# Eight projection tiles placed between the steps of six attention pairs, the sample's row by one-column matmuls, the value bias added after the weighing

## The chip, the cores and the metric

The kernel runs on the 8 cores of one Trainium2 chip; each core computes a part of the prompt (256 own tokens) and one sample. The metric is the device time in microseconds of the slowest core, the median of several runs. All arithmetic is f32; the large products are made of three matmuls on a value split into a high part (fp32r) and the rest.

## What the kernel must compute

One inference step of a mixer layer, for a prompt of 2,048 tokens and for 8 samples of one token. Cut to what matters here:

```
h = RMSNorm(x) * (1 + scale(c)) + shift(c);  z = h @ w_in      # pu pg dq dk dv dg ch cb cc cg sq sk sv sg
A  pool of pu over windows 2/4/8/16, minus pu, per group times w_pool, times pool_scale
B  dilated attention on dq, dk, dv: 6 heads x 64, (128,1) (512,4) (2048,16) mixed, ALiBi
C  cb * conv3(cc * ch)
D  window attention on sq, sk, sv: 4 query heads, 2 kv heads, window 128, per-head sinks, ALiBi
y = concat(A, B, C, D) * silu(pg, dg, cg, sg)
x <- x + gate(c) * (y @ w_out);   out = RMSNorm(x) * final_g
```

The new K and V rows, the last pooling and convolution rows and the same for each sample's cache are outputs too.

## The kernel before

Values first: `w_ada` gives scale, shift and gate, the tokens are normalised and transposed, and dv and sv are projected into DRAM (`v_dram`). Then the other columns of `w_in` are taken as 26 tiles of 128 (`PROJ`). Each tile's 512 KB of weights comes by a DMA of SP into one of two `w_raw` buffers (`raw_load`), ScalarE (ACT) casts it to `w_hi` (`raw_high`, L1019), VectorE (DVE) takes the rest into `w_lo` (`raw_low`, L1275), and the buffer is free for the next but one. `w_hi` and `w_lo` are rings of three. TensorE (PE) then makes the tile's column groups (`project`, L658 to L660: 24 matmuls each). A dk tile has 4 groups, an sk, pu, ch or cc tile 2, the others 1. The groups use PSUM banks 0 and 1 in turn, and ACT or DVE empties them (`evac`) after DVE has put the tile's shift column into `zb` (L1327). Steps of the sample's own attention (`decode`) stand between the tiles from pu1 on. Once the last dk tile is done, POOL issues 13 DMAs that load V from `v_dram` (L593), adds the value bias `vb` to all of it (L616, L618), and stores the K and V outputs (L622).

The attention has 10 pairs of units: 6 dilated ones, 4 of the window. A pair takes a slot: PE makes the scores (L803), DVE the logits (L1444), ACT the exponentials (L1103), PE turns them (L817), ACT copies them to `p_t` (L1118), PE weighs the values (L842, L844 or L834 to L837), DVE normalises (L1462), PE turns the result (L857), DVE gates it (L1474, L1478). `scores(0)` stands between the last projection tiles.

During the slots the nine parts k of `w_out` come through the same two `w_raw` buffers. DVE scales each by the gate (`scale_out`, L1285), ACT and DVE split it, and POOL makes the sample's row of the output from the raw part: L650 multiplies it by the column of y, L653 adds it to `s_acc`. A buffer is free once POOL and DVE have both used it (`ys_added`, `wo_scaled`). At the end (`last_slots`) PE makes the output products, `out_part(b, n, k0, k1)`, of four accumulators (b, n) of 128 tokens by 512 columns, and two products with a column of ones for the sample's row (L919); DVE and ACT finish the sample's row and the two blocks of tokens: residual, squares, root, scale.

The order on each engine is that of the program text; every wait is on a semaphore.

## Time and profile before

| what | value |
|---|---|
| median of 3 runs | 411.03 us (407.69 to 412.83) |
| the profiled execution: own time (its span; nothing else of it is given) | 408.5 us |
| spans of its 8 cores | 396.2 to 408.5 us |
| PE busy, instructions | 358.5 us (88%), 2372 |
| DVE, ACT, POOL busy | 179.8, 141.0, 94.1 us |
| chain that ended last | PE 68%, DMA 19%, DVE 8% |
| last matmul ends | about 402 us |

The span runs from a core's first to its last instruction, and the rows are those of the slowest core (core 3). PE busy counts overlapping matmuls once and says nothing about the clock: PEclk is the granted share of 2.4 GHz, so 0.50 is 1.2 GHz, and a stretch at 0.50 needs twice the time for the same matmuls. The stages are: values up to about 122 us, projections up to 288 us, slots up to about 376 us with output products among the last, the rest of the output products up to 402 us, and the end.

### The profile page before, as it was taken

How to read it: one execution, taken by the hardware profiler on the slowest of the kernel's cores; microseconds unless marked ns; L12 is line 12 of the kernel's file. 1: busy time of each engine (PE TensorE's matmuls, PEld its weight loads, DVE VectorE, ACT ScalarE, POOL GpSimd, SP SyncE). 2: the span in 40 equal slices, each digit the busy share in tenths (PEclk: the TensorE clock that was granted, in tenths of full speed). 3: DMA queues.
4: the chain of work that ended last, by engine and by line, in shares of the span. 5: the costliest groups of instructions: out<-in, count | busy, mean ns of one | idle time of the engine just before them, and what ended most of it. 6: DMA issues, size and time to landing. Idle time of an engine off the chain costs nothing.

```text
span 408.5 us, 5849 instructions; the slowest of 8 cores (396.2 to 408.5 us)
## 1 busy us (share of the span) xinstructions
PE 358.5 (88%) x2372; PEld 300.4 (74%) x2372; DVE 179.8 (44%) x324; ACT 141.0 (35%) x249; POOL 94.1 (23%) x66
## 2 busy tenths in 40 slices
PE   1156989999999999999896959989999798989993
PEld 0005977577589799999895859779888687877682
DVE  2146543722211414023567535564464667571434
ACT  1226552241220322133331154225457457460132
POOL 0005010010010200070796000100219557760000
PEclk9999999999999999998796989999999689566998
DMA  7994898719820422079326933462011311500002
GB/s 205 263 284 185 247 288 220 246 52 285 327 93 0 126 114 99 5 197 321 110 100 73 171 124 133 77 110 97 2 53 53 104 53 53 207 2 0 0 2 103
DMA packets 18371, 52.91 MB, mean 130 GB/s; under 512 B 2711, under 2 KB 3000, under 8 KB 18214
## 3 DMA queue, kind: packets, MB, share of 16 engines
q1 hardware_dynamic: 15544, 43.88, 36.7%
q0 software_dynamic: 2800, 8.65, 7.8%
q8 instruction: 19, 0.31, 0.4%
q14 instruction: 8, 0.07, 0.0%
HBM read 47.97 MB, written 4.57 MB: 129 GB/s over the span
## 4 chain that ended last, share of the span: by engine, by line
PE 68%; DMA 19%; DVE 8%; issue 2%; ACT 2%; SPq 0%; DVEq 0%; ACTq 0%
PE psum L658 15%; PE psum L659 14%; PE psum L660 14%; DMA ada<-w_ada 8%; DMA w_raw<-w_tiles 6%; PE psum L803 5%; PE psum L842 5%; PE psum L817 4%; DMA g_bc<-norm_g 3%; DMA x_in<-x_rows 2%; PE psum L675 2%; DVE w_lo L1275 1%; PE psum L704 1%; PE psum L691 1%; DVE lg L1444 1%
## 5 line engine op out<-in xcount | busy, mean ns | idle before, releaser
L658 PE MATMUL psum<-h_hi_b,w_hi 128*128 128x260 f32 (+3 forms) x288 | 89.0, 309 | 10.1 <-DVE z_c L1365 4.6
L659 PE MATMUL psum<-h_lo_b,w_hi 128*128 128x260 f32 (+3 forms) x288 | 88.1, 306 | 0.0
L660 PE MATMUL psum<-h_hi_b,w_lo 128*128 128x260 f32 (+3 forms) x288 | 87.8, 305 | 0.0
L658 PEld LDWEIGHTS psum<-h_hi_b,w_hi 128*128 128x128 f32 x288 | 58.1, 202 | 12.3 <-DVE w_lo L1275 6.8
L659 PEld LDWEIGHTS psum<-h_lo_b,w_hi 128*128 128x128 f32 x288 | 58.4, 203 | 0.0
L660 PEld LDWEIGHTS psum<-h_hi_b,w_lo 128*128 128x128 f32 x288 | 58.3, 202 | 0.0
L1275 DVE TENSOR_TENSOR w_lo<-w_raw,w_hi 128x1024 fp32r<-128x1024 f32 x26 | 34.1, 1314 | 49.2 <-ACT w_hi L1019 46.2
L1019 ACT CAST w_hi<-w_raw 128x1024 fp32r<-128x1024 f32 x26 | 27.1, 1047 | 37.5 <-DMA w_raw<-w_tiles 19.6
L650 POOL TENSOR_SCALAR w_raw<-w_raw,y_t 128x1024 f32<-128x1024 f32 x8 | 24.4, 3051 | 30.5 <-DVE wo L1285 30.5
L675 PE MATMUL psum<-ada,c_silu 128*32 128x512 f32 x96 | 15.8, 754 | 11.8 <-DMA ada<-w_ada 11.8
L571 POOL DMA_DIRECT2D v_dram<-v_stage x11 | 6.2, 566 | 76.7 <-ACT v_stage L1029 76.7
L842 PE MATMUL psum<-v,p_t 128*128 128x64 f32 x168 | 21.6, 284 | 2.5 <-DVE o_nat L1462 2.5
L842 PEld LDWEIGHTS psum<-v,p_t 128*128 128x128 f32 x168 | 21.2, 204 | 2.7 <-issue 2.7
L1462 DVE TENSOR_SCALAR o_nat<-psum,stats 128x64 f32<-128x64 f32 x20 | 5.7, 284 | 38.1 <-PE psum L837 22.9
L1118 ACT COPY p_t<-psum 128x1024 f32<-128x1024 f32 x12 | 12.1, 1012 | 26.3 <-PE psum L817 26.3
L984 ACT ACTIVATE gate_bc<-x_in 128x1024 f32<-128x1024 f32 (+1 forms) x11 | 11.6, 1059 | 26.5 <-DMA x_in<-x_rows 26.5
L616 POOL TENSOR_TENSOR v<-v,vb 128x1920 f32<-128x1920 f32 (+2 forms) x3 | 17.3, 5781 | 15.2 <-DMA dec_vn<-v_dram 15.2
L817 PE MATMUL psum<-consts,lg 128*128 128x128 f32 (+1 forms) x128 | 20.3, 302 | 0.0
L658 PE MATMUL psum<-wv_hi,h_hi_b 128*128 128x512 f32 (+1 forms) x48 | 20.1, 419 | 0.0
L1103 ACT ACTIVATE lg<-lg,stats 128x1024 f32<-128x1024 f32 (+1 forms) x20 | 19.0, 951 | 1.7 <-DVE stats L1444 1.7
L653 POOL TENSOR_TENSOR s_acc<-s_acc,w_raw 128x1024 f32<-128x1024 f32 x8 | 18.8, 2356 | 0.7
L659 PE MATMUL psum<-wv_lo,h_hi_b 128*128 128x512 f32 (+1 forms) x48 | 19.0, 395 | 0.0
(237 smaller groups left out, 672.4 us busy)
## 6 DMA issues: line engine op xcount, KB each, us to landing
w_raw<-w_tiles SPq DMA_DIRECT2D x26, 512.0 KB, 4.9
ada<-w_ada SPq DMA_DIRECT2D x12, 1024.0 KB, 10.3
x_in<-x_rows SPq DMA_DIRECT2D x10, 512.0 KB, 8.5
w_raw<-w_out SPq DMA_DIRECT2D x9, 512.0 KB, 3.4
w_raw<-w_v SPq DMA_DIRECT2D x4, 512.0 KB, 11.4
consts<-const SPq DMA_DIRECT2D x1, 1947.0 KB, 14.1
v<-v_dram POOLq DMA_DIRECT2D x4, 384.0 KB, 7.9
v<-v_dram POOLq DMA_DIRECT2D x1, 1536.0 KB, 14.0
```

Source lines behind the costliest of these rows:

```text
L650: nc.gpsimd.tensor_scalar(w_raw[r % 2][:], w_raw[r % 2][:], y, None, ALU.mult).then_inc(ys_weighed, 1)
L653: nc.gpsimd.tensor_tensor(s_acc[:], s_acc[:], w_raw[r % 2][:], ALU.add).then_inc(ys_added, 1)
L658: pe.matmul(out, hi, mhi, start=start, stop=False)
L659: pe.matmul(out, hi, mlo, start=False, stop=False)
L660: return pe.matmul(out, lo, mhi, start=False, stop=stop)
L675: m = pe.matmul(psum[32 * c:32 * c + 32, b, :], c_silu[:, 4 * r + c, :], ada[n % 2][:, c, :], start=(r == 0), stop=(r == 1))
L803: m = pe.matmul(psum[r0:r1, b, at:at + k_.shape[-1]], q_, k_, start=True, stop=True)
L817: m = pe.transpose(psum[0:w, 4 + x // 512, x % 512:x % 512 + P], lg[s % 3][:, x:x + w], ident)
L842: pe.matmul(out, pt[:, P * x:P * x + P], v, start=(x == 0), stop=False)
L1019: nc.scalar.copy(dst, raw).then_inc(raw_hi, 1)
L1103: nc.scalar.activation(lg[s % 3][:, 0:u.width], lg[s % 3][:, 0:u.width], ACT.Exp, scale=-1.0, bias=stats[:, c:c + 1], accum_out=stats[:, c ...
L1275: dve.tensor_tensor(dst, raw, hi.bitcast(F32), ALU.subtract).then_inc(raw_split, 1)
```

## The change

The tiles are taken in another order: dk and sk first, then fourteen tiles of one group, and the last eight (pu, ch, cc, cb, from index `MIX` = 18 on) are no longer projected ahead of the attention. Their 14 groups and the two pool maps stand in slots 1 to 5 by the table `MIXED`: before the turn of the first unit, before and after the turn of the second. They use one PSUM bank (7) and a ring of two. Evacuations, casts, subtractions, the convolution and the pool sums follow in the slots of ACT and DVE. `scores(0)` comes after tile 17, behind all early tiles.

The value bias is left out of the dilated V. DVE adds it where it normalises (`copy_o`); POOL adds it to the window V at once and to the own dilated V rows after the last dilated weighing, before they are stored.

The parts of `w_out` begin in slot 6 (`SCALED`). The sample's row is made on PE: for each part, eight matmuls take 128 columns of the raw part as the stationary operand and y's column as the moving one (`sample_parts`); DVE adds the 8 columns up (`add_rows`), and eight transposes of one column make it a row (`sample_out`). The output products of three accumulators go part by part into slots 7 to 10 (`out_early`), those of the fourth behind the slots.

```diff
 PROJ = tuple((s[:2], int(s[2])) for s in
-             "dk0 dq0 dk1 dq1 dk2 dq2 sk0 sq0 sq1 pu0 pg0 pu1 pg1 ch0 dg0 ch1 cg0 cc0 cg1 cc1 dg1 dg2 sg0 sg1 cb0 cb1".split())
+             ("dk0 dk1 dk2 sk0 dq0 dq1 dq2 sq0 sq1 dg0 dg1 dg2 sg0 sg1 cg0 cg1 pg0 pg1 "
+             "pu0 pu1 ch0 cc0 ch1 cc1 cb0 cb1").split())
...
-FIRST_DEC = PROJ.index(("pu", 1))
-POOL_AT = PROJ.index(("dg", 2))
+MIX = PROJ.index(("pu", 0))
+FIRST_DEC = PROJ.index(("sq", 0))
...
+def ring(t):
+    return t % 3 if t < MIX else (t - MIX) % 2
+def ring_before(t):
+    return t - 3 if t < MIX + 2 else t - 2
...
+            if t >= NT - 2:
+                m = t - NT + 2
+                groups.append(("pool", NT + m, 0, OWN + 1))
             for g0, g1 in cuts:
                 groups.append((name, t, g0, g1))
-            if t == POOL_AT:
-                groups += [("pool", NT + m, 0, OWN + 1) for m in range(2)]
         of_tile = {t: [n for n, g in enumerate(groups) if g[0] != "v" and g[1] == t] for t in range(NT + 2)}
         assert all(of_tile.values())
+
+        first_mixed = of_tile[MIX][0]
+
+        def group_bank(n):
+
+            return n % 2 if n < first_mixed else 7
...
+        MIXED = {1: ((a_(0),), (b_(0),), (a_(1),)),
+                 2: ((b_(1),), (a_(2),), (b_(2),)),
+                 3: ((a_(3),), (b_(3),), (a_(4),)),
+                 4: ((b_(4),), (a_(5),), (b_(5),)),
+                 5: ((pools[0],), (a_(6),), (pools[1], a_(7)))}
+        SCALED = {PDIL: (0, 1), PDIL + 1: (2, 3), PDIL + 2: (4,), PDIL + 3: (5, 6), PDIL + 4: (7, 8)}
+        OUT_BANK = {(0, 0): 1, (0, 1): 3, (1, 0): 7, (1, 1): 0}
+
+        def scaled(j):
+
+            return SCALED.get(j, ())
+
+        def turned_bank(j):
+
+            return 7 if j < PDIL - 1 else 5
...
-                    sp.wait_ge(ys_added, r - 2 - 4 - NT + 1)
+                    sp.wait_ge(row_mm, r - 2 - 4 - NT + 1)
...
-            for t, n, c in ((v1[:], 5, slice(0, 384)), (v4[:].rearrange("p e b c -> p (e b) c"), 4, slice(0, 384)),
-                            (v16[:], 8, slice(0, 384)), (svt[:, 0:5, :], 5, slice(384, 512))):
-                nc.gpsimd.tensor_tensor(t, t, vb[:, c].unsqueeze(1).broadcast_to([P, n, c.stop - c.start]), ALU.add).then_inc(
-                    v_shifted, 1)
+            nc.gpsimd.tensor_tensor(svt[:, 0:5, :], svt[:, 0:5, :], vb[:, 384:512].unsqueeze(1).broadcast_to([P, 5, P]),
+                                    ALU.add).then_inc(v_shifted, 1)
...
-                y = y_t[:, k, OWN:OWN + 1]
-                if k == 0:
-                    nc.gpsimd.tensor_scalar(s_acc[:], w_raw[r % 2][:], y, None, ALU.mult).then_inc(ys_added, 1)
-                else:
-                    pool.wait_ge(wo_scaled, k + 1)
-                    nc.gpsimd.tensor_scalar(w_raw[r % 2][:], w_raw[r % 2][:], y, None, ALU.mult).then_inc(ys_weighed, 1)
-                    pool.wait_ge(ys_weighed, k)
-                    pool.wait_ge(ys_added, k)
-                    nc.gpsimd.tensor_tensor(s_acc[:], s_acc[:], w_raw[r % 2][:], ALU.add).then_inc(ys_added, 1)
+            def own_values():
+
+                pool.wait_ge(pv_done, NDIL)
+                own = v1[:, 3:5, :]
+                nc.gpsimd.tensor_tensor(own, own, vb[:, 0:384].unsqueeze(1).broadcast_to([P, 2, 384]), ALU.add).then_inc(
+                    v_shifted, 1)
+                pool.wait_ge(v_shifted, 3)
+                store(a["dv_own"].rearrange("(b q) c -> q b c", q=P), own)
+
+            own_values()
...
+                if n == of_tile[t][0]:
+                    split_done(pe, 4 + t)
+                if n < first_mixed:
                     emptied(pe, n - 2)
-                    hi, lo = h_cols(1, c0, c1), h_cols(0, c0, c1)
-                    for k in range(KD):
-                        mm = three(bank(n % 2, c1 - c0), w_hi[t % 3][:, k, :], w_lo[t % 3][:, k, :],
-                                   hi[:, k, :], lo[:, k, :], k == 0, k == KD - 1)
-                    mm.then_inc(group_done, 1)
-
-            def pool_map():
-
-                pe.wait_ge(diff_ready, 1)
-                for m in range(2):
-                    n = of_tile[NT + m][0]
-                    emptied(pe, n - 2)
-                    pe.matmul(bank(n % 2, OWN + 1), pool_w[:, m, :], sum_a[:, m, 8:9 + OWN], start=True, stop=True).then_inc(
-                        group_done, 1)
+                elif n == first_mixed:
+                    pe.wait_ge(dec_dve, 5)
+                else:
+                    emptied(pe, n - 1)
+                hi, lo = h_cols(1, c0, c1), h_cols(0, c0, c1)
+                for k in range(KD):
+                    mm = three(bank(group_bank(n), c1 - c0), w_hi[ring(t)][:, k, :], w_lo[ring(t)][:, k, :],
+                               hi[:, k, :], lo[:, k, :], k == 0, k == KD - 1)
+                mm.then_inc(group_done, 1)
+
+            def mixed(j, part):
+
+                if j in MIXED:
+                    if part == 0 and j > 2:
+                        pe.wait_ge(ot_copied, j - 2)
+                    for n in MIXED[j][part]:
+                        project_group(n)
...
+            def out_early(k):
+
+                split_done(pe, RAWS - Y + k)
+                if k == 0:
+                    pe.wait_ge(ot_copied, PDIL - 1)
+                for x, first in enumerate((0, 4, 7, 8)):
+                    if k == first:
+                        pe.wait_ge(y_split, x + 1)
+                for b, n in ((0, 0), (0, 1), (1, 0)):
+                    out_part(b, n, k)
+
+            def sample_parts(j):
+
+                for k in scaled(j):
+                    r = 4 + NT + k
+                    pe.wait_ge(raw_loaded[r % 2], 16 * (r // 2 + 1))
+                    if k == 0:
+                        pe.wait_ge(ys_ready, 1)
+                        pe.wait_ge(pt_copied, NDIL)
+                    elif k == scaled(j)[0]:
+                        pe.wait_ge(ot_copied, j - 1)
+                    for c in range(KD):
+                        at = KD * (k % 2) + c
+                        m = pe.matmul(psum[:, 5, at:at + 1], w_raw[r % 2][:, P * c:P * c + P], y_t[:, k, OWN:OWN + 1],
+                                      start=True, stop=True)
+                    m.then_inc(row_mm, 1)
+
             def sample_out():
 
-                pe.wait_ge(ys_added, Y)
-                pe.wait_ge(pt_copied, NU)
-                for n in range(2):
-                    m = pe.matmul(psum[0:1, 4 + n, :], consts[:, C_ONE:C_ONE + 1], s_acc[:, 512 * n:512 * n + 512],
-                                  start=True, stop=True)
+                pe.wait_ge(ot_copied, NPAIR)
+                for c in range(KD):
+                    m = pe.transpose(psum[0:1, 4 + c // 4, P * (c % 4):P * (c % 4) + P], small[:, c:c + 1], ident)
                 m.then_inc(ys_mm, 1)
...
                 scores(j)
+                sample_parts(j - 1)
+                mixed(j, 0)
                 if j > 1:
                     turn_probs(2 * j - 2)
                 weigh(2 * j - 3)
+                mixed(j, 1)
+                if j > PDIL:
+                    out_early({1: 0, 2: 1, 3: 3, 4: 5}[j - PDIL])
                 turn_probs(2 * j - 1)
+                mixed(j, 2)
+                if j > PDIL + 1:
+                    out_early({2: 2, 3: 4, 4: 6}[j - PDIL])
                 weigh(2 * j - 2)
                 turn_out(j - 2)
...
-                if t == POOL_AT:
-                    pool_map()
                 if FIRST_DEC < t:
                     decode(t - FIRST_DEC)
-                if t == EARLY_AT:
-                    scores(0)
-            for j in range(1, NPAIR):
+            scores(0)
+            for j in range(1, NPAIR + 1):
                 slot(j)
-            last_slots()
+            pe.wait_ge(x_ready, NU)
+            for k in range(4):
+                out_part(1, 1, k)
+            sample_parts(NPAIR)
+            weigh(NU - 1)
+            for k in range(4, 7):
+                out_part(1, 1, k)
+            turn_out(NPAIR - 1)
+            out_early(7)
+            out_part(1, 1, 7)
+            sample_out()
+            out_early(8)
+            out_part(1, 1, 8)
...
+                if u.swa:
+                    dve.tensor_scalar(dst, src, w, None, ALU.mult).then_inc(o_copied, 1)
+                else:
+                    dve.scalar_tensor_tensor(dst, src, w, vb[:, 64 * u.head:64 * u.head + 64], ALU.mult, ALU.add).then_inc(
+                        o_copied, 1)
...
+            def add_rows(j):
+
+                for k in scaled(j):
+                    if k == scaled(j)[0]:
+                        dve.wait_ge(row_mm, scaled(j)[-1] + 1)
+                    src, acc = psum[:, 5, KD * (k % 2):KD * (k % 2) + KD], small[:, 0:KD]
+                    if k == 0:
+                        dve.tensor_copy(acc, src).then_inc(row_added, 1)
+                    else:
+                        dve.wait_ge(row_added, k)
+                        dve.tensor_tensor(acc, acc, src, ALU.add).then_inc(row_added, 1)
...
                 logits(2 * j)
+                mixed(j, 0)
+                if j == 3:
+                    pool_sums(0)
+                add_rows(j - 1)
+                for k in scaled(j - 1):
+                    raw_low(4 + NT + k)
                 logits(2 * j + 1)
                 copy_o(2 * j - 3)
+                if j == PDIL - 1:
+                    short_conv(1)
+                    gate_conv()
+                mixed(j, 1)
+                if j == 3:
+                    pool_sums(1)
+                if j == 4:
+                    pool_sums(2)
+                if j == PDIL + 1:
+                    split_low(0)
+                mixed(j, 2)
                 copy_o(2 * j - 2)
+                if j == PDIL - 2:
+                    short_conv(0)
+                if j == PDIL - 1:
+                    branches_ready()
                 gate_o(j - 2)
-                for k in range(Y):
-                    if scale_slot(k) == j - 2:
-                        raw_low(4 + NT + k)
-                for k in range(Y):
-                    if scale_slot(k) == j:
-                        scale_out(k)
+                for k in scaled(j):
+                    scale_out(k)
...
+            slot(NPAIR + 1)
+            gated(NPAIR)
+            split_low(3)
             dve.wait_ge(end_loaded, 16 * 3)
             dve.wait_ge(ys_mm, 1)
             for n in range(2):
                 sample_half(n)
-            slot(NPAIR + 1)
-            gated(NPAIR)
             add_squares(0, 1, 40, 44)
```

PE in the second window slot. Names: `consts,lg` are turns of probabilities, `svt,p_t` weighings, `sk,q` scores, `consts,o_nat` the turned result, `wo_*,y_*` output products, `y_t,w_raw` the sample's row. Before:

```order
L803 MATMUL psum<-sk,q 128x256 [waits x_ready]
L803 MATMUL psum<-sk,q 128x256
L803 MATMUL psum<-sk,q 128x56 x2
L803 MATMUL psum<-sk,q 128x136 x2
L817 MATMUL psum<-consts,lg_116 128x128 [waits pt_copied,p_ready]
L817 MATMUL psum<-consts,lg_116 128x128 x2
L817 MATMUL psum<-consts,lg_116 64x128
L834 MATMUL psum<-svt,p_t_97 128x64 [waits o_copied,pt_copied]
```

Now, with the numbers left out (the last rows are the first of nine output products):

```order
L844 MATMUL psum<-sk,q 128x256 [waits x_ready]
L844 MATMUL psum<-sk,q 128x256
L844 MATMUL psum<-sk,q 128x56 x2
L844 MATMUL psum<-sk,q 128x136 x2
L981 MATMUL psum<-y_t,w_raw_63 128x1 [waits ot_copied,raw_loaded0]
L981 MATMUL psum<-y_t,w_raw_63 128x1 x7
L981 MATMUL psum<-y_t,w_raw_64 128x1 [waits raw_loaded1]
L981 MATMUL psum<-y_t,w_raw_64 128x1 x7
L858 MATMUL psum<-consts,lg_116 128x128 [waits pt_copied,p_ready]
L858 MATMUL psum<-consts,lg_116 128x128 x2
L858 MATMUL psum<-consts,lg_116 64x128
L877 MATMUL psum<-svt,p_t_97 128x64 [waits o_copied,pt_copied]
```

Sixteen one-column matmuls now stand between the scores and the first turn of the slot, and output products between the steps behind them.

DVE in the first slot that uses output products (slot 7), as it is now: between the logits of its two units stand the sums of the sample's row and two subtractions.

```order
L1517 ISA lg_116,stats<-psum,consts,neg_sink 128x448 [waits pt_done,s_done]
L1517 ISA stats 128x1
L1624 COPY small<-psum 128x8 [waits row_mm]
L1627 TENSOR_TENSOR small<-small,psum 128x8 [waits row_added]
L1348 TENSOR_TENSOR wo_lo_124<-wo_123,wo_hi_122 128x1024 [waits raw_hi]
L1348 TENSOR_TENSOR wo_lo_127<-wo_126,wo_hi_125 128x1024 [waits raw_hi]
L1517 ISA lg_114,stats<-psum,consts,neg_sink 128x448 [waits pt_done,s_done]
L1517 ISA stats 128x1
L1530 RECIPROCAL stats<-stats 128x1 [waits p_ready]
L1539 SCALAR_TENSOR_TENSOR o_nat_119<-psum,stats,vb 128x64 [waits ot_done,pv_done,dve_link]
L1600 TENSOR_TENSOR y_lo<-y_t,y_hi 128x4x256 [waits y_hi_ready]
```

Before, the logits of a slot followed one another and the subtraction came behind them; the split of y that the first output product needs is now the last of the row.

DVE at the end. Before (`r_s` is the sample's row, `resid` the tokens'):

```order
L1606 TENSOR_TENSOR r_s<-psum,gate_s 1x512 [waits ys_mm,end_loaded]
L1607 TENSOR_TENSOR r_s<-r_s,x_s 1x512 [waits dve_link]
L1606 TENSOR_TENSOR r_s<-psum,gate_s 1x512
L1607 TENSOR_TENSOR r_s<-r_s,x_s 1x512 [waits dve_link]
L1456 TENSOR_TENSOR stats<-stats 128x1 [waits p_ready]
L1457 RECIPROCAL stats<-stats 128x1 [waits dve_link]
L1462 TENSOR_SCALAR o_nat_119<-psum,stats 128x64 [waits ot_done,pv_done,dve_link]
L1474 TENSOR_TENSOR y_t<-psum,gates 128x128 [waits ot_done]
L1611 TENSOR_TENSOR small<-small 1x1 [waits ot_copied,sq_done]
L1523 TENSOR_TENSOR y_lo<-y_t,y_hi 128x256 [waits y_hi_ready]
```

Now:

```order
L1529 TENSOR_TENSOR stats<-stats 128x1 [waits p_ready]
L1530 RECIPROCAL stats<-stats 128x1 [waits dve_link]
L1537 TENSOR_SCALAR o_nat_119<-psum,stats 128x64 [waits ot_done,pv_done,dve_link]
L1551 TENSOR_TENSOR y_t<-psum,gates 128x128 [waits ot_done]
L1600 TENSOR_TENSOR y_lo<-y_t,y_hi 128x256 [waits ot_copied,y_hi_ready]
L1715 TENSOR_TENSOR r_s<-psum,gate_s 1x512 [waits ys_mm,end_loaded]
L1716 TENSOR_TENSOR r_s<-r_s,x_s 1x512 [waits dve_link]
L1715 TENSOR_TENSOR r_s<-psum,gate_s 1x512
L1716 TENSOR_TENSOR r_s<-r_s,x_s 1x512 [waits dve_link]
L1720 TENSOR_TENSOR small<-small 1x1 [waits sq_done]
L1725 RECIPROCAL small<-small 1x1 [waits fstd_ready]
L1726 SCALAR_TENSOR_TENSOR r_s<-r_s,small,final_g 1x1024 [waits dve_link]
```

The sample's four operations stood ahead of the last unit's normalisation and now stand behind the last split, right ahead of the tokens' residuals.

## Rows read from the trace of the kernel before

**Rows 1.** Span and mean granted clock of the fastest core.
```profile
core 7: 396.2 us, clock 0.942
```
**Rows 2.** Stretches, their length, busy time by engine (PE, PEld, DVE, ACT, POOL), clock, DMA.
```profile
173.00:280.00 107.00, 95.24 (x678) 88.93 (x676) 52.88 (x103) 33.65 (x59) 33.85 (x27) 0.91 0.58 139
280.00:320.00 40.00, 37.42 (x427) 31.77 (x427) 22.40 (x49) 23.43 (x33) 16.75 (x6) 0.99 0.18 54
320.00:357.00 37.00, 35.72 (x280) 31.00 (x280) 22.48 (x48) 18.54 (x40) 22.10 (x10) 0.73 0.29 99
357.00:376.00 19.00, 16.62 (x68) 13.40 (x68) 10.18 (x23) 6.60 (x16) 7.23 (x3) 0.64 0.01 3
376.00:402.00 26.00, 25.91 (x119) 19.59 (x117) 10.87 (x23) 7.03 (x18) 0.00 (x0) 1.00 0.02 8
```
**Rows 3.** Two single phases of the clock, same columns.
```profile
180.50:197.00 16.50, 16.44 (x116) 16.22 (x114) 3.66 (x7) 4.86 (x8) 1.27 (x3) 0.81 0.90 284
320.00:329.60 9.60, 9.60 (x67) 7.87 (x68) 5.31 (x7) 1.71 (x3) 4.15 (x3) 0.50 0.18 57
```
**Rows 4.** PE's waits in 280:376: in total, times, longest.
```profile
PE psum L842 <- DVE o_nat L1462: 2.5, 1, 2.5
```
**Rows 5.** Chain of waits, a dilated slot: start, us, what.
```profile
302.91 2.46 PE psum L803 x35
305.37 1.02 PE psum L817 x8
306.39 1.51 PE psum L842 x14
307.91 0.25 PE psum L844 x8
```
**Rows 6.** Chain of waits: a projection matmul, an output matmul, the sample's products.
```profile
276.59 0.12 PE psum L660
...
383.32 1.81 PE psum L919 x4
...
388.55 0.24 PE psum L660
```
**Rows 7.** Groups, cast, subtraction, logits: count, busy us, mean ns, idle before.
```profile
L1019 ACT CAST w_hi<-w_raw 128x1024 fp32r<-128x1024 f32 x26 | 27.1, 1047 | 37.5 <-DMA w_raw<-w_tiles 19.6
L1275 DVE TENSOR_TENSOR w_lo<-w_raw,w_hi 128x1024 fp32r<-128x1024 f32 x26 | 34.1, 1314 | 49.2 <-ACT w_hi L1019 46.2 <-PE psum L660 2.9
L1444 DVE CUSTOM_DVE_ANT_0 lg<-psum,consts 128x1024 f32<-128x1024 f32 x12 | 14.3, 1220 | 7.1 <-PE psum L803 6.5 <-PE psum L817 0.6
```
**Rows 8.** PE's order of time: matmuls that move one column.
```profile
272.51 0.82 PE L895 MATMUL psum<-consts,dec_o 6*128 6x1 f32 x6
```
**Rows 9.** Weight loads (L514) issued in 172:200, in 216:232, in 244:258.
```profile
DMA to landing us min/median/max: 3.9/8.0/10.7
...
DMA to landing us min/median/max: 8.1/11.0/15.5
...
DMA to landing us min/median/max: 3.1/3.3/5.9
```
**Rows 10.** POOL's order of time: the first V loads, and what follows the last landing.
```profile
173.52 4.82 POOL L593 DMA_DIRECT2D v<-v_dram  x7 [35.04 <-PE psum L660]
...
197.01 17.27 POOL L616 TENSOR_TENSOR v<-v,vb 128x1920 f32<-128x1920 f32 x3 [15.24 <-DMA dec_vn<-v_dram]
```
**Rows 11.** ACT in order of time, the end.
```profile
388.71 1.28 ACT L1179 ACT_TABLE_LOAD   x1
```
**Rows 12.** DVE in order of time, the end.
```profile
387.25 0.68 DVE L1607 TENSOR_TENSOR r_s<-r_s,x_s 1x512 f32<-1x512 f32 x1
...
394.64 1.27 DVE L1617 SCALAR_TENSOR_TENSOR r_s<-r_s,small,final_g 1x1024 f32<-1x1024 f32 x1
396.38 1.39 DVE L1622 TENSOR_TENSOR resid<-psum,x_own 128x512 f32<-128x512 f32 x2 [0.46 <-PE psum L660]
...
401.95 0.69 DVE L1622 TENSOR_TENSOR resid<-psum,x_own 128x512 f32<-128x512 f32 x1 [1.24 <-PE psum L660]
```

More of the change, by code:

```diff
@@ L779, in scores @@
                     for n in range(2):
[L780 removed]
+                        emptied(pe, first_mixed - 1 - n)
                 parts = []
@@ L1139, in split_high, with mixed @@
                 nc.scalar.copy(y_hi[:, k, 0:OWN], y_t[:, k, 0:OWN]).then_inc(y_hi_ready, 1)
+            def mixed(j, part):
+                if j in MIXED:
+                    for n in MIXED[j][part]:
+                        t = groups[n][1]
+                        if by_act(n):
+                            evac(n)
+                        if n == of_tile[t][-1] and t + 2 < NT:
+                            raw_high(4 + t + 2)
             def slot(j):
@@ L1165, in _ @@
                     decode(t - FIRST_DEC)
-                if t == EARLY_AT:
-                    slot(0)
-            for j in range(1, NPAIR + 1):
+            for j in range(NPAIR + 1):
                 slot(j)
```

158 lines of the change are left out of this document (68 added, 90 removed).

## The prediction

> **What bounds the kernel now.** I read the clock of the page and of the cores first, then stretches, the waits, the chain, and single rows for prices. All rows are of core 3, the slowest; core 7 needs 12 us less for the same program with a higher mean clock [rows 1], so clock phases are worth several per cent. From 173 us on (the last dk tile is done) PE is busy in nearly all of each stretch [rows 2]: it is the bound, and what it loses is idle time and clock. Idle: 107.00 - 95.24 = 11.8 us in the projections; 2.6 + 1.3 + 2.4 = 6.2 us in 280:376. Clock, as length times (1 - PEclk): 107 x 0.09 = 9.6 us in the projections, of which 16.5 x 0.19 = 3.1 at 0.81 [rows 3]; 0.4 + 10.0 + 6.8 = 17.2 us in 280:376. A phase at half clock follows a wait: PE waits 2.5 us for `o_nat` just before 320 [rows 4], and 9.6 us at 0.50 follow [rows 3]. Together 44.8 us of loss can go. The last stretch of matmuls is full, at clock 1.00 [rows 2], and 6.6 us of DVE and ACT work follow.
>
> **The change, part by part.**
>
> *Projections among the slots.* A dilated slot is 2.46 us of scores, two turns of 1.02, two weighings of 1.51 + 0.25, and a last turn of a quarter: 8.3 us [rows 5]. The 14 groups are 24 matmuls each, 0.12 apart [rows 6], 2.9 us. Their matmuls move, none goes. A mixed slot becomes 8.3 + 3 x 2.9 = 17 us of PE work. In it DVE has two logits of 1.22 and one or two subtractions of 1.2 to 1.3 [rows 7], with evacuations of half a microsecond each: well under 17. Each group needs the bank emptied by the evacuation of the group before, and a turn of 1.02 us or more stands between them, which covers shift column and evacuation; I put slots 2 to 5 at no wait. If the cover failed, some 0.5 us at each of 14 places. What this and the spread output products can remove is the 6.2 + 17.2 = 23.4 us of idle time and clock in 280:376.
>
> *New waits there.* `scores(0)` now stands behind all early tiles, and the first turn needs both logits, 2 x 1.22 [rows 7]: 2.5 us of idle PE, formerly covered by two tiles. In slot 7 the first output product needs the split of y; ahead of it DVE waits for the 32 row matmuls, then does the sums, two subtractions (2 x 1.3), a window logit (estimated at 0.6, half a full one), a normalisation (three short operations, estimated at 0.6) and the split (1.2, L1275 for as many elements): 5.2 us, against a turn and a weighing of 2.3 on PE. That is 2.9 us of wait. Each is as long as the wait of [rows 4], which a half-clock phase followed; one of 9.6 us costs 4.8, none costs 0; I take 3 each. Sum 2.5 + 2.9 + 6 = 11.4 us, between 5.4 and 15.
>
> *The sample's row on PE.* 9 parts x 8 matmuls. A fp32 matmul is two instructions in the records: three `dec_o` products are the x6 of [rows 8]. So 144. The nearest price is the same form, one moved column with 128 stationary ones: 0.82 us for six, less the end of the last, about 0.11 each. The weighings agree: 1.51 / 14 = 0.108 with 64 columns moved, so the stationary side sets the pace [rows 5]. Lower end 0.25 / 8 = 0.031 (32 stationary columns), upper end 0.22 (half clock): 4.5 to 32 us. I take 0.11: 15.8 us, in slots 7 to 10 and behind them, where PE has no other wait that they could fill but the one above. The old products of 1.81 us go [rows 6]; eight transposes of 0.11 come. Net +14.9 us.
>
> *POOL.* It no longer multiplies and adds the parts, and no longer shifts dilated V. Buffers are then freed by the row matmuls. A part is issued after the previous slot's rows and lands in 3.3 us with quiet DMA [rows 9], before the slot ends. PE, not POOL, paced the end; I count nothing. The own V store goes behind the last dilated weighing, some 40 us ahead of its reader. Nothing.
>
> *Early tiles.* Fourteen tiles of 2.9 us of PE now stand in a row; before, tiles of 5.8 stood among them. A weight tile takes landing + cast 1.05 + subtraction 1.3 [rows 7], two buffers in turn: with a landing of 3.3, (3.3 + 2.4) / 2 = 2.9 us, just PE's pace. The V loads [rows 10] now start 6 us earlier; beside them landings take 8.0 and up to 10.7, beside the stores 11.0 and up to 15.5 [rows 9]. At 8.0 a tile takes 5.2 us, at 11.0 6.7. The loads last 23 us, from 173.5 to 197.0 [rows 10]; sk0 and three prepared tiles (7 + 9 us) cover most of it, and I find 4 us of idle PE at sq1. The stores then hit tiles of 2.9 us where they hit tiles of 5.8: 7 us of idle there. 11 us against 11.8 before, and clock phases as before: nothing, between -10 (loads keep pace, half of 21.4 gone) and +8 (every tile of the stores' 17 us at 6.7).
>
> *The end.* The sample's row is now finished behind the last split, 2.9 us (12 matmuls of 0.24 [rows 6]) before PE ends, and DVE takes it ahead of the tokens. From the end of its transposes: four operations to 2.8; squares and the 1.28 us table load [rows 11] to 4.9, since no other work of DVE lies beside them now; root, inverse and the 1.27 us product to 6.7; two residuals (1.39) and their squares to 9.0; the third residual and a product of 1.29 to 11.3; then, from the fourth residual on, what 401.95 to 408.5 is now, 6.6 [rows 12]: 17.9 us. PE ends at 2.9 of these, so 15.0 us follow where 6.6 do: +8.4. Nothing hides it.
>
> **Sum.** 408.5 + 14.9 - 23.4 + 11.4 + 0 + 8.4 = 419.8 us for the profiled execution. It is 2.5 us under the median of 411.03 and inside the runs' 407.69 to 412.83, so I do not add that: **420 us**, slower by 2.2%. The losses of 44.8 us would have to shrink to 16 for 2% faster: 408.5 - 44.8 + 14.9 + 8.4 = 387, and 16 more is 403.
>
> **The rivals.**
> A. *Cover is enough*: PE finds work at every point, the two new waits cost nothing (a logit and a split are done by the time), the clock stays up through the slots, and the denser row of early tiles loses half of before: 408.5 + 14.9 - 23.4 - 10.7 + 8.4 = **398 us**. For it: 280:320 at 0.99 shows that slots without fillers hold the clock while PE is fed [rows 2]. Against: the order of DVE in slot 7. It decides if no wait of PE over about 2 us is left behind the early tiles.
> B. *Half of that*: the slots run clean, the early tiles as before: 408.5 + 14.9 - 23.4 + 8.4 = **408 us**, up to 413 with one short clock phase.
> C. *A lower clock in the mixed stage.* In 180.5:197 PE is full with projection matmuls and is granted 0.81 [rows 3]. If that holds for 60 of the 85 us of slots 1 to 5, which are now as dense, 60 x 0.23 = 14 us come on top: **434 us**. Against: 280:320 was nearly full at 0.99. This is a rule of the Trainium skill (TensorE: Matmul & The Clock Gate, Seeing it yourself): once three cores of a die run dense matmuls, a limiter takes the die to 13/16 while the load lasts; by that rule the mixed stage would always run so. The trace agrees with it for 16.5 us, and not for the 107 us as a whole, whose mean is 0.91 [rows 2].
>
> **How the numbers follow.** Forecast case 0.40, with 414 to 428 as its own range; A 0.19, B 0.30, C 0.11. Faster by over 2% (under 402.8) is A: 0.19. Within 2%, about what a measurement can tell from no change, is B: 0.30. Slower (over 419.3) is the forecast and C: 0.51. The forecast stands close to that line, so these two run into each other. The range reaches from A's value to just under C's: **398 to 432 us**; it leaves out half of A and most of C.
>
> **What would show it.** Row matmuls 0.11 apart, some 16 us in sum (near 0.03: the term falls by 11 us). PE idle about 2.5 us before the first turn and 3 us before the first output product of slot 7, with 0.50 behind them. Landings of 8 us and more under the single-group tiles and PE waiting for `w_lo` by 11 us in sum. About 15 us from the last matmul to the end, beginning with `r_s`. Half clock in all of the window slots, a clock of 0.81 in the mixed ones, or evacuations that PE waits for at most groups would make it wrong upwards; a mixed stage and window slots without a wait, downwards.

## The result, with the profile after

The changed kernel takes 449.81 us in the median of five runs (444.82 to 452.85); the kernel before takes 411.03 in five (407.69 to 413.27). The ratio is 1.085, with a 95% interval of 1.075 to 1.096. I had forecast 420 us, a range of 398 to 432, and the side "slower". The side came; the time lies 18 us above the range. In three of the five runs of the changed kernel one die ran at a lower clock; the ratios here, and the times of r11, are of runs without that (444.82 and 447.05 us for the changed kernel).

The page of the slowest core: busy engines, and the granted clock in 40 slices (9 is 90% or more of full speed).

```profile
PE 374.2 (84%) x2520; PEld 317.1 (72%) x2520; DVE 171.9 (39%) x339; ACT 141.7 (32%) x243; POOL 32.6 (7%) x47
...
PEclk9996989999999999995979999999999765886895
```

The cores: span and mean granted clock.

```profile
core 7: 443.0 us, clock 0.906
die 0 (median of its cores): 433.8 us, clock 0.911
die 1 (median of its cores): 436.6 us, clock 0.909
```

The stretches of core 7, in the columns of [rows 2]: early tiles, first pair and mixed slots, slot 6, slots 7 to the last matmul, tail.

```profile
173.00:247.00 74.00, 57.65 (x403) 49.99 (x401) 23.05 (x48) 28.48 (x52) 9.94 (x15) 0.88 0.68 162
247.00:338.00 91.00, 85.77 (x841) 77.24 (x840) 42.92 (x111) 32.82 (x45) 1.40 (x2) 1.00 0.14 42
338.00:345.00 7.00, 7.00 (x76) 6.37 (x75) 2.47 (x10) 4.65 (x9) 0.00 (x0) 1.00 0.01 2
345.00:429.00 84.00, 79.89 (x419) 69.28 (x419) 38.50 (x80) 22.34 (x49) 2.53 (x2) 0.74 0.20 68
429.00:443.00 14.00, 0.00 (x0) 0.00 (x0) 7.09 (x13) 5.25 (x14) 0.00 (x0) 0.58 0.18 75
```

On this core the mixed stage is clean: 91 us at 1.00. (On six of the eight cores 3.4 us at 0.50 begin within 1.6 us behind its first wait, of 2.7 us.) The stretch behind it is not: PE is busy for 80 of 84 us, at a clock of 0.74. What PE does when that clock falls, in order of time (start, length, line, form, count; in brackets the idle time before and who ended it):

```profile
344.92 1.09 PE L844 MATMUL psum<-sk,q 64*128 64x256 f32 x12
345.94 3.83 PE L981 MATMUL psum<-y_t,w_raw 128*128 128x1 f32 x32
349.63 1.10 PE L858 MATMUL psum<-consts,lg 128*128 128x128 f32 x4
350.52 3.09 PE L885 MATMUL psum<-v,p_t 128*128 128x64 f32 x14
353.54 0.44 PE L887 MATMUL psum<-v,p_t 128*32 128x64 f32 x8
357.13 0.76 PE L687 MATMUL psum<-wo_hi,y_hi 128*128 128x512 f32 x1 [3.14 <-DVE y_lo L1600]
...
374.60 0.63 PE L687 MATMUL psum<-wo_hi,y_hi 128*128 128x512 f32 x1
...
378.11 0.39 PE L687 MATMUL psum<-wo_hi,y_hi 128*128 128x512 f32 x1
```

Two of its five phases of half clock (a phase is a stretch with one granted clock), and the sum of the five (same columns as above):

```profile
349.40:363.10 13.70, 10.56 (x48) 9.18 (x47) 6.38 (x11) 2.49 (x9) 2.53 (x2) 0.50 0.29 99
366.50:376.80 10.30, 10.30 (x41) 9.26 (x41) 4.64 (x14) 3.56 (x10) 0.00 (x0) 0.50 0.30 103
...
sum 44.50, PE 41.36 PEld 35.84 DVE 21.06 ACT 11.08 POOL 2.53; mean PE 8.27 PEld 7.17 DVE 4.21 ACT 2.22 POOL 0.51
```

The first phase begins at 349.4, at the end of the 32 row matmuls and 4.6 us ahead of the wait of 3.14 us that I had named as its cause. On core 1 each of the five phases begins in a block of row matmuls or within 1.2 us behind it (blocks 340.5 to 344.2, 357.8 to 361.5, 373.1 to 375.1, 386.2 to 390.6, 404.7 to 408.4; phases from 344.6, 361.7, 375.3, 389.0, 409.5), and so do all 40 of these phases on the eight cores. In the kernel before it is another thing that stands ahead of them: each of its 21 half-clock phases from `scores(0)` to the last matmul begins in a wait of 1.3 us or more or within 1.8 us behind one.

**Where the 34.5 us went**, slowest core to slowest core (408.5 to 443.0). I compare from 150 us on, where all cores are in the tiles. "Clock" is here the time by which the instructions of half-clock phases exceed the mean pitch of the same form at full clock, not length times (1 - PEclk).

| part | before | after | difference |
|---|---|---|---|
| PE idle, 150 us to `scores(0)` | 11.8 | 16.3 | +4.5 |
| clock there | 7.1 | 5.1 | -2.0 |
| PE idle from `scores(0)` on | 6.3 | 8.9 | +2.6 |
| clock from there on | 14.5 | 18.9 | +4.4 |
| row work at full clock (19.2 - 2.8 of clock + 0.8, against 1.8) | 1.8 | 17.2 | +15.4 |
| last matmul to the end | 6.6 | 14.5 | +7.9 |
| rest (in part where 150 us falls in the tiles) | | | +1.7 |

Each group of experiments has its own runs of before. Since ratios carry about 1%, I also give three quantities of each profile, as the median of its eight cores, for "the window stage": from the scores of slot 7 to the last matmul. Half clock is the length of its phases there.

| kernel | ratio to before (95%) | stage | idle | half clock | row matmuls |
|---|---|---|---|---|---|
| before | 1 | 59.7 | 3.7 | 23.8 | on POOL |
| changed | 1.085 (1.075 to 1.096) | 80.4 | 3.6 | 37.6 | 17.2 |
| r1, 32 columns | 1.064 (1.060 to 1.069) | 77.3 | 3.7 | 29.0 | 17.7 |
| r2, one in eight | 1.022 (1.018 to 1.026) | 62.5 | 9.6 | 17.0 | 2.0 |
| r3, on POOL | 1.067 (1.062 to 1.073) | 78.1 | 21.6 | 29.0 | 0 |
| r4, transposes earlier | 1.072 (1.065 to 1.079) | 80.4 | 3.6 | 37.6 | 17.1 |
| r5, turned round | 1.015 (1.005 to 1.025) | 59.3 | 4.8 | 3.4 | 8.2 |
| r6, r5 with the end | 1.014 (1.005 to 1.022) | 59.9 | 5.4 | 3.4 | 8.2 |
| r7, split first | 1.071 (1.062 to 1.080) | 77.1 | 0.5 | 34.2 | 17.1 |
| r8, late stores | 1.059 (1.046 to 1.072) | 80.4 | 3.6 | 37.6 | 17.2 |
| r9, r5 doubled | 1.033 (1.023 to 1.043) | 65.7 | 3.1 | 6.8 | 15.9 |
| r12, one partition | 1.029 (1.019 to 1.038) | 65.4 | 3.1 | 5.2 | 15.9 |
| r10, together | 0.974 (0.966 to 0.982) | 55.6 | 2.5 | 0 | 8.2 |

### The profile page after: what moved, and what is told of

It reads as the page before. It is cut to its first block, busy times and chain, and to the rows that moved or that the text cites. A ratio compares the mean times of both kernels' runs of the same rounds, so it can differ in the third digit from the quotient of the medians.

```text
span 443.0 us, 6131 instructions; the slowest of 8 cores (429.6 to 443.0 us)
## 1 busy us (share of the span) xinstructions
PE 374.2 (84%) x2520; PEld 317.1 (72%) x2520; DVE 171.9 (39%) x339; ACT 141.7 (32%) x243; POOL 32.6 (7%) x47
## 4 chain that ended last, share of the span: by engine, by line
PE 69%; DMA 16%; DVE 8%; ACT 4%; issue 2%; SPq 0%; DVEq 0%; ACTq 0%
PE psum L687 15%; PE psum L688 14%; PE psum L689 14%; DMA w_raw<-w_tiles 7%; DMA ada<-w_ada 5%; PE psum L981 4%; PE psum L885 4%; PE psum L844 4%; PE psum L858 4%; DMA g_bc<-norm_g 3%; DMA x_in<-x_rows 2%; PE psum L704 2%; DVE w_lo L1348 2%; PE psum L733 2%; ACT w_hi L1080 1%
## 5 line engine op out<-in xcount | busy, mean ns | idle before, releaser
L688 PE MATMUL psum<-h_lo_b,w_hi 128*128 128x260 f32 (+3 forms) x288 | 85.6, 297 | 0.0
L687 PEld LDWEIGHTS psum<-h_hi_b,w_hi 128*128 128x128 f32 x288 | 55.5, 193 | 12.7 <-issue 8.4
L688 PEld LDWEIGHTS psum<-h_lo_b,w_hi 128*128 128x128 f32 x288 | 55.5, 193 | 0.0
L689 PEld LDWEIGHTS psum<-h_hi_b,w_lo 128*128 128x128 f32 x288 | 55.5, 193 | 0.0
L687 PE MATMUL psum<-wo_hi,y_hi 128*128 128x512 f32 x36 | 19.0, 527 | 3.1 <-DVE y_lo L1600 3.1
L981 PEld LDWEIGHTS psum<-y_t,w_raw 128*128 128x128 f32 x144 | 19.7, 221 | 1.0 <-issue 0.6
L981 PE MATMUL psum<-y_t,w_raw 128*128 128x1 f32 x144 | 19.9, 272 | 0.5 <-DVE y_t L1551 0.5
L858 PEld LDWEIGHTS psum<-consts,lg 128*128 128x128 f32 (+1 forms) x128 | 16.8, 159 | 4.5 <-ACT lg L1163 3.2
L1517 DVE CUSTOM_DVE_ANT_0 lg<-psum,consts 128x1024 f32<-128x1024 f32 x12 | 14.6, 1222 | 11.9 <-PE psum L844 11.7
L689 PE MATMUL psum<-wv_hi,h_lo_b 128*128 128x512 f32 (+1 forms) x48 | 18.9, 393 | 0.0
```

The costliest lines, as they stand in the source:

```text
L687: pe.matmul(out, hi, mhi, start=start, stop=False)
L688: pe.matmul(out, hi, mlo, start=False, stop=False)
L689: return pe.matmul(out, lo, mhi, start=False, stop=stop)
L858: m = pe.transpose(psum[0:w, 4 + x // 512, x % 512:x % 512 + P], lg[s % 3][:, x:x + w], ident)
L981: m = pe.matmul(psum[:, 5, at:at + 1], w_raw[r % 2][:, P * c:P * c + P], y_t[:, k, OWN:OWN + 1], start=True, stop=True)
L1517: dve.tensor_tensor_reduce(out=lg[s % 3][:, 0:u.width], in0=src, in1=u.off, scale=u.slope, scalar=neg_sink[:, u.head:u.head + 1] if u.swa ...
```

## The experiments

**r1: 32 columns instead of one.**

```diff
-    m = pe.matmul(psum[:, 5, at:at + 1], w_raw[..], y_t[:, k, OWN:OWN + 1], ..)
+    m = pe.matmul(psum[:, 5, at:at + 32], w_raw[..], y_t[:, k, OWN:OWN + 1].broadcast_to([P, 32]), ..)
```

> The changed kernel with one edit: each of the 144 row matmuls moves 32 copies of the y column instead of one, into 32 columns of bank 5; the number of matmuls and the weights they load stay. Theory N (narrow matmuls): every one of the half-clock phases of the window slots begins within 1 us of the end of a block of row matmuls, because a block that moves one column a time leaves the array nearly idle. Then the phases go or shrink from some 38 us to under 20, the row matmuls stay at 0.11 to 0.12 us, and the time falls by 6 to 12 us, to about 440. Rival S (small work): it is the turns and window weighings themselves, with or without the row, that bring half clock, as in the kernel before, where 24 us stood there without any row matmul; then nothing moves: 449 us, phases of 35 us or more. Rival P: the matmuls get dearer with 32 columns (up to 0.14 us): 453 us.

Measured: the row matmuls cost the same (17.7 us), half clock falls from 37.6 to 29.0 us, the stage by 3.1. By the ratio it is 8 us, of which this stage explains only the 3.1; the early tiles were 2.6 us shorter in this profile, which the edit does not touch. In the stage it is less than theory N asked for: the phase of slot 9 is gone, those of slots 8 and 10 stay, and stand behind the row matmuls as before. Neither theory in full.

**r2: seven of eight row matmuls left out.**

```diff
-    for c in range(KD):
+    for c in range(KD - 1, KD):
```

> The changed kernel with seven of the eight row matmuls of each part left out (their eighth of the sample's row alone is computed; waits, sums and transposes stay). It prices the term of the row: 126 of 144 instructions at 0.112 to 0.118 us are 14 to 15 us. Theory N: the half clock goes with them, another 6 to 12 us: 424 to 430 us. Rival S: only the 14 to 15 us go: 435 us. Rival W (DVE or the loads pace the window slots, and the row filled time that PE would have waited): less than 10 us go, 440 us or more.

Measured: 15.2 us of row work go and 20 us of half clock, while 6 us of idle time come, so the stage is 17.9 us shorter. The row's price of 0.11 us each stands. Both N and W are in it. What is left of half clock stands at waits: on each core the phases of the window stage begin in its waits of 5.9 and 1.7 us or within 1.1 us behind them. Mixing and spreading with almost no row work is still at 1.022.

**r3: the row back on POOL.** (Edit: the multiply and add of each part as before, `sample_parts` and `add_rows` out.)

> The changed kernel with the sample's row given back to POOL as in the kernel before (multiply and add of each part on POOL, two matmuls of a one-column weight at the end), everything else as changed: mixed slots, value bias on the result, spread output products. PE loses 17.2 + 0.8 us of row work and gets 1.8 back: -16.2. Theory N: 6 to 8 us of clock go too: about 426 us. Rival S: 434 us. Rival O (POOL paces the parts, 9 times two operations of 1.3 us or more, and the buffers come free later): 436 us or more, with PE waiting for w_out splits. If it stays above 420, mixing and spreading by themselves are no gain over the 411 of before.

Rival O it is, for the larger part: the run takes 435.96 us, PE's row work goes, and 18 us of waits come in its place. Groups of PE's waits in the window stage:

```profile
PE psum L701 <- DVE y_lo L1597: 6.3, 1, 6.3
PE psum L914 <- DVE o_nat L1534: 6.1, 1, 6.1
PE psum L872 <- ACT p_t L1173: 4.8, 2, 4.4
PE psum L701 <- DVE wo_lo L1345: 3.6, 2, 3.2
```

The 6.3 us in slot 7 are no mark of POOL's row, since r2 has 5.9 there without it. Behind them DVE waits for parts of `w_out` (4.2 us in two waits), whose buffers POOL frees late, and its two subtractions of slot 7 take 2.97 us beside POOL, where the changed kernel has 2.35. Each half-clock phase of the stage begins in one of PE's waits of 3 us or more or within 0.2 us behind it. So mixing and POOL's row do not fit together as they stand.

**r4: the transposes of the sample's row 24 matmuls earlier.** (Edit: `sample_out()` ahead of `out_early(7)`, into banks 4 and 2.)

> The changed kernel with the eight transposes of the sample's row moved ahead of the last two rounds of output products (24 matmuls earlier, into banks 4 and 2, which are free by then), so that DVE and ACT finish the sample while PE still multiplies. Theory E (the end is DVE's chain behind the sample): the tail from the last matmul to the end falls from 14.5 us to 7, and the time by 7 to 8 us, to 442. Rival: DVE is late with the last split because the sample's steps stand beside it, and PE waits for it: under 3 us gained.

Measured: the tail is 11.9 us instead of 14.5. Theory E misses; the rival has the size, 2.6 us, but not the cause, since PE's idle time stays at 3.6 us. (The rest of the ratio's fall is not the edit's: the early tiles were 4.3 us shorter in this profile.) The first token half of DVE stands behind the sample's product, as before:

```profile
421.24 1.27 DVE L1727 SCALAR_TENSOR_TENSOR r_s<-r_s,small,final_g 1x1024 f32<-1x1024 f32 x1
422.44 1.27 DVE L1732 TENSOR_TENSOR resid<-psum,x_own 128x512 f32<-128x512 f32 x2
```

PE's last matmul ended at 421.2. DVE could not take the sample up before its last split of y at 415.6.

**r5: the row matmuls turned round.**

```diff
-    for c in range(KD):
-        m = pe.matmul(psum[:, 5, at:at + 1], w_raw[r % 2][:, P * c:P * c + P], y_t[:, k, OWN:OWN + 1],
-                      start=True, stop=True)
+    for n in range(2):
+        m = pe.matmul(psum[32 * n:32 * n + 1, 5, :], y_t[:, k, OWN:OWN + 1],
+                      w_raw[r % 2][:, 512 * n:512 * n + 512], start=(k == 0), stop=(k == Y - 1))
```

> The changed kernel with the row matmuls turned round: the y column is the weight (one column) and the part of w_out is moved, 512 columns at a time, two matmuls a part, summed over the nine parts in bank 5 on partitions 0 and 32. DVE's sums and the eight transposes of the end go; the turned output of the window pairs goes to bank 4. The price on PE by [rows 6] is the same, 1.81 us a part against 16 x 0.118 = 1.89, but now the array is full of moved columns. Theory N, now as a share only (32 copies took 3.6 of the 15.7 us that the window slots' clock costs, leaving out the rows took 10.6): the clock's cost falls by 8 to 10 us, since a block of row work no longer stands among the turns and weighings as more small work: time 7 to 11 us under the changed kernel, a ratio to before of 1.05 to 1.07. Rival D (it was the length of the rows alone, not their kind, that let the clock fall): no change beyond 2 us.

Measured: half clock falls from 37.6 to 3.4 us and the stage by 21 us. The window stage of the slowest core has a clock of 0.97 where it had 0.74:

```profile
339.30:398.60 59.30, 54.44 (x304) 38.92 (x303) 36.62 (x72) 23.11 (x52) 2.68 (x2) 0.97 0.28 96
```

Theory N forecast 7 to 11 us; the stage alone gave twice that, for two reasons. The clock gave more than I thought, and the row matmuls cost 8.2 us, half of the price that I had read from [rows 6]. r9 and r12 take these two apart. The half clock that is left begins on each core in the wait of slot 7 (3.3 us) or within 0.9 us behind it. The edit also drops DVE's sums of the row and moves the turned results to bank 4, which no run separates from the kind of matmul; r1, which changes the moved columns and where they are put, gives 8.6 of the 34 us.

**r9 and r12: kind, length, partition.** r9 issues each of r5's row matmuls twice; r12 sends both halves to partition 0.

```diff
-    psum[32 * n:32 * n + 1, 5, :]
+    psum[0:1, 5, :]
```

> r5 with each row matmul issued twice (the sample's row comes out doubled), so that the rows take as long on PE as the one-column ones did: r5 needed 8.2 us for them, half of what I had put, and the changed kernel 17.2. It tells kind from length. Theory N (kind): the clock's cost in the window slots stays at 1 to 3 us, and the time is r5's plus 8 us: ratio to before 1.03 to 1.04. Rival D (length of the row blocks): the clock's cost comes back to 10 us or more, ratio 1.055 or more.

> r5 with both halves of each part summed into partition 0 instead of partitions 0 and 32 (the second half of the sample's row is added to the first, so the row is wrong): the same 36 instructions of 512 columns. In r5 one took 0.21 us, in the kernel before 0.43 to 0.47 (four of them 1.81 us). Theory C (matmuls whose outputs lie in different groups of 32 partitions run beside each other): the instruction takes 0.43 us here, 15 to 16 us in sum instead of 8.2, the time is r5's plus 7 to 8 us, a ratio to before of 1.032 to 1.036. Rival (the one-column weight is loaded faster, or accumulation helps): 0.21 us, ratio 1.015 as r5.

r9: the row takes 15.9 us, nearly the 17.2 of the changed kernel, and half clock stays at 6.8 us instead of 37.6. It is the kind of work, not its length: theory N. Without any row work there is half clock too (23.8 us before, 17.0 in r2), but there a wait of 1.3 us or more stands ahead of each phase. r12: the same 36 instructions take 0.43 us instead of 0.21. Eight of them, PE's order of time in r5 and in r12:

```profile
340.33 1.88 PE L978 MATMUL psum<-w_raw,y_t 128*1 128x512 f32 x8
```

```profile
345.89 3.59 PE L978 MATMUL psum<-w_raw,y_t 128*1 128x512 f32 x8
```

So two matmuls whose outputs stand on partitions 0 and 32 run beside each other, and on one partition they run in turn. (That both halves add into the same bank in r12 is not it: the kernel before puts its products on partition 0 of two banks, and four instructions take 1.81 us [rows 6].) The Trainium skill has this (TensorE: Matmul & The Clock Gate, Part 3: Packing small matmuls — row/col tiling): a matmul that fills only a few output partitions leaves most of the array idle, and several run at once when each output starts at another multiple of 32. The trace agrees, with 0.21 against 0.43 us.

**r6: r5 with the sample finished while PE multiplies.** (Edit: DVE's two sample halves ahead of the last `copy_o`; ACT's squares and root ahead of `split_high(3)`.)

> As r5, and the sample is finished from the last row matmul on, 13 us before PE ends: DVE takes its two residual halves before the last window value, ACT its squares and root before the last split of y. Moving the transposes alone ahead by 24 matmuls brought only 2.6 us of tail, because DVE still did the whole sample ahead of the first token half. Theory E: the tail falls from 14.5 to 7 us, so 5 to 7.5 us less than r5. Rival: the last split of y comes later by the sample's steps, PE waits for it up to 3 us, and half of it is lost.

The tail falls from 14.0 to 9.7 us, not to 7; the early tiles of this profile were 3.6 us longer than r5's, so the ratio hardly shows it. What is late now, DVE in the end of r6:

```profile
403.94 1.28 DVE L1709 SCALAR_TENSOR_TENSOR resid<-resid,small,final_g 128x1024 f32<-128x1024 f32 x1
405.14 0.69 DVE L1714 TENSOR_TENSOR resid<-psum,x_own 128x512 f32<-128x512 f32 x1
```

The fourth token half, ready since 403.0, waits behind the first token's product.

**r7: the split of y first in slot 7.** (Edit: `split_low(0)` ahead of the row sums, the second subtraction behind the normalisation.)

> The changed kernel with DVE's order in slot 7 changed: the split of y first, then the sums of the row, one subtraction, the second subtraction only after the logits and the normalisation. It takes away most of PE's wait of 3.1 us before the first output product. Theory W (prediction: a half-clock phase follows a wait, and each costs 3 us): wait and phase go, 4 to 6 us. Rival N (the fall at the end of the row matmuls came before the wait began, so the wait does not bring it): only the wait goes, 1.5 to 3 us, and a phase of half clock of about 10 us stays in slot 7.

Idle time in the window stage falls from 3.6 to 0.5 us, half clock only from 37.6 to 34.2. Its slowest core, same columns as above:

```profile
344.50:421.60 77.10, 76.60 (x420) 66.28 (x419) 38.60 (x80) 22.04 (x49) 2.56 (x2) 0.78 0.21 74
```

PE has no wait over 0.5 us left in these 77 us, and a clock of 0.78. On all eight cores each phase of the stage begins in a block of row matmuls or within 1.1 us behind it. This is the run that fells my reason as the only one for the clock. The Trainium skill (TensorE: Matmul & The Clock Gate, HAM oscillation) tells of gaps: a wait for data that is long enough, between groups of matmuls, sends the clock back to half. By that rule r7 would have been at full clock in this stage, and its trace does not agree. In r3, where the phases begin at waits of 3.2 to 6.8 us, a wait did go ahead of them.

**r8 and r11: the stores out of the early tiles.** r8 is the changed kernel, r11 the kernel before, where they wait for the last but one tile. (The diff is r8's, shortened; r8 also stores the own V rows only once y is split.)

```diff
+    tile_emptied(pool, last_tile("sk"))
+    pool.wait_ge(dec_mm, 1)
+    pool.dma_start(dec_kv[:], a["dec_v"]).then_inc(dec_loaded, 16)
+    pool.wait_ge(group_done, first_mixed + 1)
     ...
     store(a["sv_own"]...)
     ...
```

> The changed kernel with five of POOL's stores (own window values, own and sample columns of K) moved behind the first mixed group, out of the stretch in which the fourteen early tiles are fed; the load of the decode values goes ahead of them. It tests the early term. Theory F (feed: four weight landings of 9.5 to 11.2 us beside these stores make the waits there): PE idle from 150 us to scores(0) falls from 13.4 us to 6 to 8, with a phase of half clock less, and the time by 5 to 9 us. Rival V (the V loads, which stay, make the waits): under 2 us.

> The kernel before with its six stores moved behind the last but one projection tile in the same way. By theory F the stores cost the old order of tiles too, 3 to 6 us of its 10.8 us of idle time there: ratio 0.985 to 0.993. By rival V: 1.00. If it gains as much as the stores give the changed kernel, the gain belongs to the stores and not to the new order.

Weight loads issued from 188 to 207 us, issue to landing: in the changed kernel, then in r8.

```profile
DMA to landing us min/median/max: 9.2/10.6/11.2
```

```profile
DMA to landing us min/median/max: 3.6/4.3/4.9
```

In the median core PE idles 6.4 us instead of 13.4 between 150 us and `scores(0)`, and 5.2 us of half clock (2.6 by length times (1 - PEclk)) stand there instead of 17: theory F. In the old order the same move shows no gain: 406.1 us in two runs against 406.5 in four of the kernel before (405.6 to 410.7), with 10.1 us of idle time against 10.8. The stores cost the new order alone, where tiles of 2.9 us stand beside them.

**r10: together.** r6 with the late stores, slot 7's order of r7, and the fourth token half ahead of the first token's product.

> r6 with three more edits: the late stores of r8, slot 7's order of r7 (it took the wait of 3.1 us away), and at the end the fourth token half ahead of the first token's product on DVE. By what the single runs gave: r6 at 1.014 to before, less 3 us of the wait, 2 to 3 us of tail (9.7 to 7) and, by theory F, 5 to 9 us of early feed: 0.975 to 0.995. By rival V 0.995 to 1.003.

It takes 396.87 us (396.49 to 397.14), a ratio of 0.974 (0.966 to 0.982) to the kernel before: faster than both. Its page and its window stage:

```profile
PE 346.7 (88%) x2404; PEld 286.4 (73%) x2404; DVE 173.5 (44%) x330; ACT 140.9 (36%) x243; POOL 33.3 (8%) x47
```

```profile
330.50:386.10 55.60, 53.07 (x304) 37.69 (x303) 39.36 (x76) 25.12 (x57) 2.72 (x2) 1.00 0.29 102
```

The stage is at full clock throughout, on all eight cores: it has neither one-column row matmuls nor a wait over 0.8 us. The wait of 2.7 us before the first turn is still there, with 3.4 us of half clock behind it on seven of the cores. The tail is 8.8 us, still longer than the 6.6 of the kernel before.

## Why the prediction was wrong, point by point

- **The row on PE, +14.9: right.** Measured +15.4 at full clock, 0.112 us an instruction (r2 took 126 of 144 away and 15.2 us with them). The profile's group has 19.9 us busy on the slowest core, with its share of half clock in it:

```profile
L981 PE MATMUL psum<-y_t,w_raw 128*128 128x1 f32 x144 | 19.9, 272 | 0.5 <-DVE y_t L1551 0.5
```

- **"What this and the spread output products can remove is the 6.2 + 17.2 = 23.4 us of idle time and clock in 280:376": this is the step that failed**, together with the 6 us of clock that I put beside it. I took the whole of the late idle time and clock away and gave 11.4 us back, so -12.0; measured from `scores(0)` on: idle +2.6, clock +4.4, so +7.0. That is 19 of the 23 us between 11.3 forecast and 34.5 measured. The sum let the clock fall behind a wait only, and gave the 144 row matmuls a price in time and none in clock. "A phase at half clock follows a wait" holds for each phase of the kernel before from `scores(0)` on; it is not the only way. A block of one-column matmuls brought half clock with no wait ahead of it: r7 removes the wait of slot 7 and keeps five phases on its slowest core, r5 and r9 keep the row, with 512 moved columns, and all but the one at the wait are gone. The kernel before could have warned me. On core 1 it has one phase of 23.9 us with waits of only 0.8 and 0.5 us in it, and I did not look at what PE did there, small turns and weighings:

```profile
343.60:367.50 23.90, 21.97 (x91) 17.94 (x88) 16.31 (x35) 9.23 (x25) 13.20 (x5) 0.50 0.24 89
```

  Besides, length times (1 - PEclk) was too dear a price: 17.2 by it, 14.5 by the pitch of instructions. In part that is because a phase holds idle time too, 1.5 us in those of core 3.
- **The new waits, 2.5 and 2.9 us: right in size, the second by luck.** Measured 2.67 before the first turn and 3.14 in slot 7. Half clock followed the first for 3.4 us on six of eight cores, where I had put 3 us of cost; the second stands inside a phase that had already begun. In slot 7 two misses cancel. PE's turn and weighing took 4.4 us at half clock where I put 2.3, and DVE needed 7.2 us from the end of the row matmuls to the end of the split where I put 5.2. Of these the split alone took 2.67 where I put 1.2:

```profile
354.31 2.67 DVE L1600 TENSOR_TENSOR y_lo<-y_t,y_hi 128x1024 fp32r<-128x1024 f32 x1
```

  POOL adds the bias to the own V block from 354.10 to 355.90, beside it. The cause is shown by r7, where the split comes 5.6 us before POOL's addition and another operation, the second subtraction, has moved beside it. Now the split takes 1.22 us and the subtraction 2.71, where it takes half of 2.35 in the changed kernel:

```profile
347.79 1.22 DVE L1600 TENSOR_TENSOR y_lo<-y_t,y_hi 128x1024 fp32r<-128x1024 f32 x1
353.37 1.82 POOL L677 TENSOR_TENSOR v<-v,vb 128x768 f32<-128x768 f32 x1 [32.35 <-PE psum L887]
353.57 2.71 DVE L1348 TENSOR_TENSOR wo_lo<-wo,wo_hi 128x1024 fp32r<-128x1024 f32 x1
```

- **Cover in the mixed slots, no wait: right but for 2.6 us.** No core of the changed kernel was granted 0.81 at any time, so rival C did not come.
- **Early tiles, 0: too low.** Measured +2.5 on the slowest core, +3.5 in the medians (idle 10.8 to 13.4, clock 4.4 to 5.3), inside the bounds of -10 to +8. The 7 us of idle time "beside the stores" were there: r8 takes 7.0 away.
- **The end, +8.4: right, 7.9 measured.** It begins with `r_s`, as forecast.

## What to carry to other kernels

Ask of every half-clock phase what the tensor engine executed ahead of it, not only whether it waited: a block of back-to-back matmuls that each move one column counts as busy in the profile, and half clock followed it. Waits of 1.3 us and more stood ahead of it in other runs, so both are worth removing; r10 has neither in its window stage, and no half clock there. The product of one vector with a matrix was cheaper here with the vector as the weight and the matrix moved, the halves on different groups of 32 output partitions: 8.2 us against 17.2, and the clock stayed up. And where a change packs small tiles together, look which background transfers run beside them; in the old order those may have cost nothing. And look what POOL does beside an operation of DVE that PE waits for: here its addition made 1.2 us into 2.7.

## What was not expected of the hardware

- Half-clock phases with the engine full: 41.4 of 44.5 us busy in the five phases of core 7, 76.6 of 77.1 us in the stage of r7. With 512 moved columns a matmul, the same row left 3.4 to 6.8 us of them, at the wait of slot 7.
- Moving 32 copies of a column instead of one costs nothing (17.7 against 17.2 us) and removed 8.6 of 37.6 us of half clock. Why slot 9's phase went and slot 8's stayed is open.
- Two one-partition matmuls of 512 columns took 0.21 us each on partitions 0 and 32, and 0.43 on one partition.
- At half clock the row matmuls take twice the time, as the output matmuls nearly do (0.43 us instead of 0.23). On core 7 a block of 32 took 5.56 us and not 2 x 3.83, but it began 1.6 us before the clock fell. Seventeen instructions at half clock start within 3.4 us, 0.213 apart, and thirty at full clock within 3.3 us, 0.112 apart:

```profile
L981 PE MATMUL psum<-y_t,w_raw x17: 352/352/352, 366.7 to 370.1; 128*128 128x1 f32 x17
L981 PE MATMUL psum<-y_t,w_raw x30: 250/250/271, 345.9 to 349.2; 128*128 128x1 f32 x30
```

- A subtraction on DVE of 128x1024 takes 1.22 us alone and 2.67 to 2.71 with POOL's addition of 128x768 beside it, and 1.83 in r5, where they overlap for 0.75 us only.
